# Chunked gated DeltaNet: one transposition for two heads' tokens, scales folded into the decayed products, and the first inverse by a subtraction

### What is the reference?

```python
q = chunks(q) * (dk ** -0.5); k = chunks(k); v = chunks(v)      # q, k L2-normalised
gc = jnp.cumsum(g, axis=-1)
decay = jnp.where(tril, jnp.exp(gc[..., :, None] - gc[..., None, :]), 0.0)
kk = jnp.einsum('bnhid,bnhjd->bnhij', k, k)
a_mat = jnp.where(strict, beta[..., None] * kk * decay, 0.0) + jnp.eye(L)
rhs = jnp.concatenate([v * beta[..., None], k * (beta * jnp.exp(gc))[..., None]], axis=-1)
sol = lax.linalg.triangular_solve(a_mat, rhs, lower=True, unit_diagonal=True)
u, w = sol[..., :dv], sol[..., dv:]
qk = jnp.einsum('bnhid,bnhjd->bnhij', q, k) * decay
k_dec = k * jnp.exp(gc[..., -1:] - gc)[..., None]
def step(s, inp):                                               # one chunk after the other
    v_new = u_c - w_c @ s
    o = qd_c @ s + qk_c @ v_new
    s = s * gl_c + k_dec_c.T @ v_new
```

### Which lines change?

- `turn`: eight matmuls per chunk, each turning one head's 128x64 block against the identity, become four transpositions of 128x128, each turning two heads at once. For this `c` is laid out chunk by chunk, so that the two heads' tokens lie side by side, and each group is loaded with one DMA per chunk, in runs of 64 tokens (256 bytes) instead of 256 tokens (1024 bytes), 128 tokens for group 0 and for the last group of two chunks.
- `x0`: the scale s = beta/|k|² is multiplied into k·k and k·q where the decay is, with two operations of 128x128 elements per chunk instead of one of 128x256. The first inverse is then identity minus the first level's mask product, made by one DVE subtraction (128x128, out of SBUF). Gone are the four matmuls of `x0`, POOL's product `S0`, and two DVE operations that read PSUM. The scale of k_dec joins its exponential (`ers`). `DD` changes halves: the subtraction gives the transpose, `x0t` turns it.
- The order: `sums` of the next group goes from `solve` to the end of `5b`, `cols` from the front of the next group's `pair` to `solve`.

```diff
-            for a, ts in ((0, TP), (P, 0)):
-                sp.dma_start(env.c0[:, :, a:a + P], env.proj[3 * AW:3 * AW + CONV, ts:ts + P].rearrange(
+            for a, ts in enumerate((TP, TP + 64, 0, 64)):
+                sp.dma_start(env.c0[:, a, :, :], env.proj[3 * AW:3 * AW + CONV, ts:ts + 64].rearrange(
...
         if g:
-            out["pair"].insert(0, ("grp", g, "cols"))
...
         if g + 1 < NG:
             out["2b"].append(("grp", g + 1, "decay"))
-            out["solve"].append(("grp", g + 1, "sums"))
+            out["5b"].append(("grp", g + 1, "sums"))
+            out["solve"].append(("grp", g + 1, "cols"))
...
-                ts = first_token(GROUPS[g][0])
-                w = L * len(GROUPS[g])
-                sp.dma_start(C[g % 2][:, :, 0:w], env.proj[3 * AW:3 * AW + CONV, ts:ts + w].rearrange(
-                    "(c p) t -> p c t", p=P)).then_inc(c_in[g % 2], 16)
+                for n in GROUPS[g]:
+                    ts = first_token(n)
+                    sp.dma_start(C[g % 2][:, slot(n), :, :], env.proj[3 * AW:3 * AW + CONV, ts:ts + L].rearrange(
+                        "(c p) t -> p c t", p=P)).then_inc(c_in[g % 2], 16)
...
-                elif s == "turn":                                   # POOL
-                    ins = pool.tensor_tensor(S0[k][:, :, :], bc(env.identc[:, :], 1, 2), bc(s_[:, n, :], 2, L), ALU.mult)
...
-                        ins = dve.tensor_scalar(negs[:, tiles, :], s_[:, tiles, :], -1.0, None, ALU.mult)
+                        ins = dve.tensor_tensor(ers[:, tiles, :], er[:, tiles, :], s_[:, tiles, :], ALU.mult)
...
-                        ins = dve.tensor_tensor(KQ[k][:, :, :, :], B[k][:, 0:256].rearrange("p (q a m) -> p q a m", q=2, a=2),
-                                                bc(E[n // 4 % 2][:, k, :, :], 2, 2), ALU.mult)
+                        wait(dve, "dve", "grp", n // 4, "cols")
+                        for p in range(2):
+                            ins = dve.scalar_tensor_tensor(
+                                out=KQ[k][:, p, :, :], in0=B[k][:, P * p:P * p + P].rearrange("p (a m) -> p a m", a=2),
+                                scalar=s_[:, n, p:p + 1], in1=bc(E[n // 4 % 2][:, k, p, :], 1, 2), op0=ALU.mult, op1=ALU.mult)
...
-                        ins = dve.tensor_tensor(kd[n % 8][:, :, :], pairs(B[k][:, 0:256]), bc(er[:, n, :], 2, P), ALU.mult)
+                        ins = dve.tensor_tensor(kd[n % 8][:, :, :], pairs(B[k][:, 0:256]), bc(ers[:, n, :], 2, P), ALU.mult)
                     elif s == "x0":
-                        wait(dve, "dve", "grp", n // 4, "cols")
-                        wait(dve, "pool", "prep", n, "turn")
+                        wait(dve, "pool", "prep", n, "pair")
...
-                        for p in range(2):
-                            ins = dve.scalar_tensor_tensor(out=DD[k][:, 0, p, :], in0=B[k][:, p * L:p * L + L],
-                                                           scalar=negs[:, n, p:p + 1], in1=S0[k][:, p, :],
-                                                           op0=ALU.mult, op1=ALU.add)
+                        ins = dve.tensor_tensor(DD[k][:, 1, :, :], bc(env.identc[:, :], 1, 2), M[k][:, 0, :, :], ALU.subtract)
...
                         for i in range(2):
-                            for x, p in XP:
+                            for p in range(2):
                                 a = (2 * i + p) * P
-                                ins = pe.matmul(b[half(x), a:a + P], Cn[:, 4 + 4 * i + 2 * p + x, tok(n)], env.ident[:, :],
-                                                start=True, stop=True)
-                    elif s == "x0":
-                        wait(pe, "dve", "prep", n, "turn")
-                        wait(pe, "pool", "prep", n, "turn")
-                        for x, p in XP:
-                            ins = pe.matmul(b[half(x), p * L:p * L + L], M[k][half(x), 0, p, :], S0[k][half(x), p, :],
-                                            start=True, stop=True)
+                                ins = pe.transpose(b[:, a:a + P], Cn[:, k, 4 + 4 * i + 2 * p:6 + 4 * i + 2 * p, :].rearrange("p x t -> p (x t)"),
+                                                   env.ident[:, :])
```

More of the change, by code:

```diff
@@ L727, in _ @@
             sp.wait_ge(saved, 16 * 6)
-            sp.wait_ge(env.c_in, 32)
+            sp.wait_ge(env.c_in, 64)
         @block.gpsimd
@@ L1148, in has @@
         if kind == "prep":
-            return {"pair": ("pe", "dve", "pool"), "turn": ("pe", "act", "dve", "pool"), "x0": ("pe", "dve"),
+            return {"pair": ("pe", "dve", "pool"), "turn": ("pe", "act", "dve"), "x0": ("dve",),
                     "x0t": ("pe", "act", "pool"), "solve": ("pe", "act")}.get(
@@ L1201, in at @@
             return nc.alloc_sbuf_tensor_at("d_" + name, shape, F32, offset=offset)
-        C = [env.c0, at("c1", [P, CC, 4 * L], env.c_at + 4 * CC * 4 * L)]
+        C = [env.c0, at("c1", [P, 4, CC, L], env.c_at + 4 * CC * 4 * L)]
         top = env.c_at + 2 * 4 * CC * 4 * L
         o = [at(f"o{i}", [P, 4, 2, P], top + i * 4096) for i in range(2)]
-        sq = [at(f"sq{i}", [P, HB, 4 * L], a) for i, a in enumerate((top + 2 * 4096, env.level_at))]
+        sq = [at(f"sq{i}", [P, 4, HB, L], a) for i, a in enumerate((top + 2 * 4096, env.level_at))]
         t1 = at("t1", [P, 2, 2, P], top + 3 * 4096)
@@ L1215, in stage_delta @@
         DD = [sb(f"dd{i}", [P, 2, 2, L]) for i in range(4)]
-        S0 = [sb(f"s0{i}", [P, 2, L]) for i in range(4)]
         kbe = [sb(f"kbe{i}", [P, 2, P]) for i in range(4)]
@@ L1230, in stage_delta @@
         vec = sb("vec", [P, 10, NC, 2])
-        eg, er, kn2, r2, s_, negs, nk, bq, ms, rso = (vec[:, i, :, :] for i in range(10))
+        eg, er, kn2, r2, s_, ers, nk, bq, ms, rso = (vec[:, i, :, :] for i in range(10))
         gm = sb("gm", [P, 96])
@@ L1267, in U_of, with head_c, landed @@
             return pairs(WU[n % 8][:, 256:512])
+        def head_c(n, c):
+            return chunk_c(n)[:, slot(n), c, :]
+        def landed(g):
+            return 16 * sum(len(GROUPS[i]) for i in range(2 - g % 2, g + 1, 2))
         def kind_of(n):
@@ L1329, in _ @@
                 if kind == "grp" and s == "sums":
-                    w = L * len(GROUPS[n])
-                    pool.wait_ge(c_in[n % 2], 16 * ((n + 1) // 2))
+                    m = len(GROUPS[n])
+                    pool.wait_ge(c_in[n % 2], landed(n))
                     wait(pool, "pe", "grp", n - 1, "sums")
                     for i in range(2):
-                        half_c = C[n % 2][:, 4 * i:4 * i + 4, 0:w]
-                        pool.tensor_tensor(sq[i][:, :, 0:w], half_c, half_c, ALU.mult).then_inc(sq_made, 1)
+                        half_c = C[n % 2][:, 0:m, 4 * i:4 * i + 4, :].rearrange("p m h t -> p m (h t)")
+                        pool.tensor_tensor(sq[i][:, 0:m, :, :].rearrange("p m h t -> p m (h t)"), half_c, half_c,
+                                           ALU.mult).then_inc(sq_made, 1)
                     continue
@@ L1372, in _ @@
                                              ALU.mult)
-                elif s == "turn":
[L1374 to L1377, removed]
-                    ins = pool.tensor_tensor(S0[k][:, :, :], bc(env.identc[:, :], 1, 2), bc(s_[:, n, :], 2, L), ALU.mult)
                 elif kind == "scan":
@@ L1388, in _ @@
                     pool.wait_ge(cleared, 4)
-                    pool.wait_ge(env.c_in, 32)
+                    pool.wait_ge(env.c_in, 64)
                     for x in range(2):
@@ L1394, in _ @@
                     for cc in range(2):
-                        src = C[0][:, 0:HB, L * cc:L * cc + L].rearrange("p h (f r t) -> p h f r t", f=2, r=2)
-                        for r in range(2):
-                            ins = pool.tensor_copy(Qm[:, :, cc, r, :, TS * r:TS * r + TS], src[:, :, :, r, :])
+                        for h in range(HB):
+                            src = head_c(cc, h).rearrange("p (f r t) -> p f r t", f=2, r=2)
+                            for r in range(2):
+                                ins = pool.tensor_copy(Qm[:, h, cc, r, :, TS * r:TS * r + TS], src[:, :, r, :])
                 else:
@@ L1430, in _ @@
                     elif s == "sums":
-                        act.wait_ge(env.c_in, 32)
+                        act.wait_ge(env.c_in, 64)
                         for i in range(2):
-                            act.activation(sq[i][:, :, 0:w], C[0][:, 4 * i:4 * i + 4, 0:w], ACT.Square).then_inc(sq_made, 1)
+                            act.activation(sq[i][:, :, :, :].rearrange("p m h t -> p m (h t)"),
+                                           C[0][:, :, 4 * i:4 * i + 4, :].rearrange("p m h t -> p m (h t)"), ACT.Square
+                                           ).then_inc(sq_made, 1)
                         continue
@@ L1453, in _ @@
                             wait(act, "pe", "prep", solved(n - 4), "solve")
```

(37 more changed lines are left out.)

### What did one profiled run look like?

How to read it: one execution, slowest core, us unless ns; L and a number is a source line. 1 busy time by engine, 2 the same in 40 slices (tenths; PEclk the granted TensorE clock), 3 DMA queues, 4 the chain that set the end, 5 groups by cost and what they waited for, 6 DMA issues and landing times. The chain is left out here.

```text
span 2028.7 us, 34282 instructions
## 1 busy us (share of the span) xinstructions
PE 1945.0 (96%) x14050; PEld 1759.9 (87%) x14050; DVE 746.8 (37%) x1482; ACT 634.4 (31%) x1283; POOL 590.6 (29%) x456
## 2 busy tenths in 40 slices
PE   7999999999998888899799999999999999999998
PEld 7899999999994566678699879999999999999997
DVE  5211777111125664565553182222222222222225
ACT  5101222100016664344443245222222222222222
POOL 3111111111132002543354144333333333333333
PEclk9999999999998998999899999999999999999999
DMA  4322223522227213131253232111111111111114
GB/s 119 108 89 88 76 88 118 209 88 88 88 97 238 92 64 84 44 96 39 62 158 105 104 125 88 47 43 42 42 42 42 42 42 42 42 42 42 42 60 169
DMA packets 159273, 169.22 MB, mean 83 GB/s; under 512 B 14187, under 2 KB 130043, under 8 KB 159150
## 3 DMA queue, kind: packets, MB, share of 16 engines
q1 hardware_dynamic: 152814, 141.52, 22.7%
q10 hardware_dynamic: 6336, 25.96, 3.2%
HBM read 126.84 MB, written 40.55 MB: 83 GB/s over the span
## 5 line engine op out<-in xcount | busy, mean ns | idle before, releaser
L2369 DVE TENSOR_TENSOR t_acc<-t_acc,t_B 128x512 f32<-128x512 f32 x252 | 173.3, 688 | 538.6 <-PE t_B L2475 538.6
L116 PE MATMUL i_ps<-x_hi,i_w_lo 128*128 128x384 f32 x1008 | 337.5, 335 | 0.0
L116 PE MATMUL i_ps<-x_hi,i_w_hi 128*128 128x384 f32 x1008 | 337.2, 335 | 0.0
L116 PE MATMUL i_ps<-x_lo,i_w_hi 128*128 128x384 f32 x1008 | 337.2, 335 | 0.0
L2462 PE MATMUL t_B<-t_merged_hi,t_wm_lo 128*128 128x384 f32 x768 | 256.9, 335 | 1.0 <-POOL t_wm_lo L2052 1.0
L2462 PE MATMUL t_B<-t_merged_lo,t_wm_hi 128*128 128x384 f32 x768 | 256.6, 334 | 0.0
L2462 PE MATMUL t_B<-t_merged_hi,t_wm_hi 128*128 128x384 f32 x768 | 256.6, 334 | 0.0
L106 POOL TENSOR_TENSOR i_w_lo<-i_w_raw,i_w_hi 128x1024 fp32r<-128x1024 f32 x44 | 105.4, 2395 | 433.4 <-ACT i_w_hi L101 433.4
L2052 POOL TENSOR_TENSOR t_wm_lo<-t_raw,t_wm_hi 128x1024 fp32r<-128x1024 f32 x49 | 118.8, 2425 | 295.9 <-ACT t_wm_hi L2127 295.9
L116 PEld LDWEIGHTS i_ps<-x_lo,i_w_hi 128*128 128x128 f32 x1008 | 189.8, 188 | 0.0
L116 PEld LDWEIGHTS i_ps<-x_hi,i_w_lo 128*128 128x128 f32 x1008 | 189.7, 188 | 0.0
(11 more groups left out here) (344 smaller groups left out, 3465.9 us busy)
## 6 DMA issues: line engine op xcount, KB each, us to landing
proj<-i_out ACTq DMA_DIRECT2D x44, 576.0 KB, 2.8
i_w_raw<-in_w_in SPq DMA_DIRECT2D x44, 512.0 KB, 3.9
t_raw<-in_w_up SPq DMA_DIRECT2D x32, 512.0 KB, 4.2
t_raw<-in_w_down SPq DMA_DIRECT2D x32, 512.0 KB, 3.6
t_gates<-proj SPq DMA_DIRECT2D x48, 192.0 KB, 2.7
a_k_cache<-in_cache_attn_k SPq DMA_DIRECT2D x8, 1024.0 KB, 6.1
a_v_cache<-in_cache_attn_v SPq DMA_DIRECT2D x8, 1024.0 KB, 5.3
d_c<-proj SPq DMA_DIRECT2D x3, 1536.0 KB, 7.6
```

Source lines behind the costliest of these rows:

```text
L116: last = pe.matmul(out, a[s][:, c, :], b[:, c, tokens], start=k == 0, stop=k == n - 1)
L2369: dve.tensor_tensor(a, a, B[(ND * j + d) % 4][:, :], ALU.add).then_inc(added, 1)
```

### What were the times without the change?

| | |
|---|---|
| median of 3 runs | 2030.17 us (2026.6 to 2032.75) |
| span of the profiled execution | 2028.7 us, mean granted TensorE clock 0.988 |
| busy: PE, PEld, DVE, ACT, POOL | 96%, 87%, 37%, 31%, 29% of the span |
| chain that ended last | PE 48% of the span, DVE 1%, the rest under 1% |
| PE busy, 860 to 880, 880 to 900, 900 to 920, 920 to 940 us | 18.42, 18.87, 17.84, 18.87 us of 20 |
| DVE busy in the same four | 10.22, 12.99, 10.57, 13.09 us |
| 1536 KB load of `c`, issue to landing, median | 7.6 us |

### What happened to the run time?

The kernel now needs 0.81% more time.

| | before | after |
|---|---|---|
| median, runs beside each other | 2031.46 us (4 runs) | 2047.3 us (4 runs) |
| ratio, 95% interval | | 1.0081, 1.0061 to 1.0100 |
| the same again, in one later series on another chip | 2033.17 us (11 runs) | 2050.02 us (6 runs), 1.0085, 1.0066 to 1.0104 |
| span of the profiled execution | 2028.7 us | 2046.6 us |
| delta stage, first load of `c` to the store of the state | 213.5 us | 231.0 us |

The change makes the kernel about 16 us slower. Of the 17.9 us between the two spans 17.5 us lie in the delta stage. There PE is busy for 188.2 us against 189.9 before, although over 14 us of its work are gone, since what is left ran for longer at the lower clock; and it is idle for 42.8 us against 23.6.

A forecast was written before the change was run, and what follows sets the result against it. PE's work bounds the delta stage first, but the PE, ACT, DVE, POOL round trip decides at group heads. A 3 to 4 us gain, less 2 to 3 us for later loads, gave 2028 us, range 2016 to 2040.

The forecast's parts named there:

- the likeliest outcome no change: Whole kernel: time within 0.3% of before, chance 0.44, against 0.31 for faster and 0.25 for slower.
- The work taken off PE, 13 us: Delta stage, PE: 6.3 us of x0 products go and turning falls from 17.2 to about 10 us.
- Most of it does not count: Group heads: the PE, ACT, DVE, POOL round trip decides, so most of PE's 13 us (0.65% if all counted) gains nothing.
- The making of the first inverse (x0) shrinks on DVE: Group heads, DVE: x0 falls from 1.62 to about 1 us; split decay product costs about 0.7 us more per group.
- 0.5 to 1 us gained per head: Net gain estimated for each group, 3 to 4 us over the delta stage.
- Sums at the end of 5b: Sums at about 915 us, 3.4 us of slack; a 13 us load makes PE wait about 1.5 us in each of two groups.
- Loads in 256-byte pieces: Loads of c in four times as many pieces: if landing takes 13 us instead of 8.3, 2 to 3 us lost.
- the strongest way to a slower kernel: 256-byte pieces double or triple landing, to 20 us; PE waits 5 to 8 us in two groups, time about 2040 us.

### Why was the prediction wrong?

The prediction was 2028 us, range 2016 to 2040, with the likeliest outcome no change. The measured ratio is 1.0081, 16 us slower. The main cause has two parts of about the same size: PE waits in group 0 for squares that stand in POOL's queue, and the new subtraction on DVE holds up the heads of the groups. A head is the stretch from a group's first k·k product to the first level of its inverse. After several of these waits the granted clock falls too.

**The first part: POOL's queue ahead of the squares of group 1.** The new order puts the sums of the next group's squares ahead of the solve. In group 0 POOL first scales the sample states (7.97 us) and then squares (4.19 us). In the kernel before the squares were done 0.3 us before PE came to the sums; now PE, which walks its list in order, comes to them before the solve and waits 4.45 + 1.12 us; the granted clock, 1.00 until 836 us, falls to 0.50 from 840 to 852 us, and four matmuls of the solve take 1.12 us instead of 0.66. From the first level of group 0's inverse to group 1 it is 41.4 us instead of 33.1, and 32.9 in a run where ACT made these squares. With the squares of group 1 made by ACT and nothing else altered, the kernel went from 1.0085 to 1.0039 of the time before; the new order alone on the kernel before, of the sums and of the roots behind them, made it 1.0045.

**The second part: the subtraction, on DVE.** Identity minus mask product reads two SBUF operands where the old operation read PSUM and one SBUF operand. Four of them took 3.31 us in group 0 and 2.06 us in group 1, where POOL worked through its mask products at the same time: the first of them started 0.29 us after one of POOL's products had started (804.78 and 804.49 us) and ended 0.15 us after that one had ended (805.90 and 805.75 us). In groups 2 and 3 four took 0.89 us, and there it was POOL that lost: its 128x512 product, started 0.16 us behind the subtraction, took 1.63 us instead of 1.04. The operations that they replaced took 1.62 us in each full group of the kernel before. The Trainium skill (GPSIMD Engine Reference, Key points) says that GpSimd "shares its SBUF interfaces with VectorE" and that they contend with DVE instructions that have two SBUF inputs; the trace agrees, with 0.83 us for each subtraction in group 0 against 0.22 in groups 2 and 3. With the subtraction made by POOL, as its own next step, the kernel went from 1.0085 to 1.0037 of the time before, and the first head from 11.3 to 8.2 us. That run shows that DVE was the wrong place for the subtraction. How much of the gain is the contention, and how much is that the subtraction no longer stands behind eight other operations of DVE, it does not show.

Point by point:

- *The work taken off PE, 13 us.* Right as a count of work: turning fell from 17.2 to 9.2 us, the x0 products, 6.3 us, are gone: 14.3 us. But PE's busy time in the stage fell by 1.7 us only, as the rest ran longer at the lower clock (the transposes of the first inverse 8.3 us instead of 5.7).
- *Most of it does not count, since the heads are bound by the round trip.* Half right. Products of the size of x0's, put back with nobody to read them, cost nothing that shows (1.0059 against 1.0085, intervals that overlap). But the turning stands ahead of the chain through ACT and DVE, and there the work does count: with ordinary matmuls in place of the transpositions, 3.84 us instead of 1.97 per group, the kernel was 8.5 us slower. The wide transposition is the good part of the change; alone on the kernel before it was not run.
- *The making of the first inverse (x0) shrinks on DVE from 1.62 to about 1 us a group; 0.5 to 1 us gained per head.* Wrong; this is one of the two steps that failed. The duration of an operation out of SBUF was taken without asking what POOL does at the time. DVE's share of x0 over the stage went from 7.3 to 8.5 us, its decay product from 7.6 to 10.0 us. In four of five heads the clock then fell as well (0.67 at 808 to 812, 0.50 at 864 to 868, 0.68 at 948 to 952, 0.57 at 988 to 992 us), which the sum had nowhere. Heads changed by +0.2, +3.9, −2.0, −0.5 and +1.9 us.
- *Sums at the end of 5b: 3.4 us of slack before the squares, a wait of 1 to 2 us in groups 2 and 3.* Wrong; the other step that failed. The slack was read from the end of group 2, where the squares of group 3 are all that POOL has to do. The case that decided was the end of group 0, with the squares of group 1, where POOL is full. In the three groups behind it PE waited not for POOL but 0.97 us each for DVE reading the PSUM bank that the sums share with the output's transposition, 2.9 us together. Two readings in this step were off as well, without deciding it: squares done at 911.89 us and sums at 915 leave 3.1 us and not 3.4, and the 8.3 us taken for the load's landing are POOL's idle time before the squares (8.5 us from the issue; the profile's median landing is 7.6).
- *Loads in 256-byte pieces, landing 13 us instead of 8.3, or up to 20 as the strongest way to a slower kernel.* Overrated. POOL started 10.6 and 10.2 us after the first issue, against 7.6 and 8.5 before, and nothing waited for it; split loads alone on the kernel before left the time at 0.9997. The Trainium skill (DMA: Bandwidth & Descriptors, Specifications) puts full rate at 512 bytes and more per transfer. The runs do not show that effect by itself: the four pieces are also issued one after the other, in the second case the last one 3.0 us after the first, and POOL started 7.2 us behind it.
- *Not seen:* in the new layout POOL copies the sample queries with 16 operations instead of 4, 2.47 us instead of 1.01, and PE waits 2.2 us there instead of 0.7.

What stays open: with the sums of all groups put back behind the solve the median fell by only 3.5 us, with those of group 1 alone by nothing that can be told from the spread, while ACT's squares gained 9. With all put back, the subtraction took 3.07 us in groups 2 and 3 instead of 0.89, and the roots followed the sums at once, so that PE waited for DVE's copy between them (2.6 us in five times); the new arithmetic with sums and roots both in their old places was not run. The two parts, 9 and 10 us, also add up to more than the whole 17. A likely reason, not shown, is that each wait also decides at which clock the next stretch runs, so that their sizes hold only one at a time: in the profiled runs of the two remedies, which were among the slow ones of their kernels, other stretches ran at half clock and the delta stage was as long as in the changed kernel. Both remedies in one kernel were not run.

### What carries over to other kernels?

Before an item is moved forward in a list that all engines share, look at the queue of every engine it needs, in every iteration and above all in the odd one (here the first group with its 8 us on POOL): the steady iteration shows slack that the odd one does not have. Here work taken from PE paid where it stood ahead of the chain that PE then waits for; where it stood beside that chain it turned into waiting, and a longer wait was followed by half clock. When an elementwise operation on DVE trades a PSUM operand for a second SBUF operand, price it beside POOL's work at that moment, not by its elements, and ask what stands ahead of it in DVE's own queue.

### What did the runs show that was not expected?

- DVE and POOL hold each other up, and not always the same one: a 128x128 f32 subtraction out of SBUF took 0.83 us (3.31 us for four) among POOL's products, and 0.22 us (0.89 for four) where POOL's own product took 1.63 us instead of 1.04. Beside a DVE mask product that reads two SBUF operands, POOL's 128x128 product took 0.91 us instead of 0.45.
- Full-width f32 transpositions (one record each) went at 1.97 us for 16, the same through ordinary matmuls (two records each) at 3.84 us: about half.
- Waits of PE of 4.45 and 1.12 us were followed by 12 us at a granted clock of 0.50 (840 to 852 us) in the changed kernel, though PE was busy throughout 844 to 852 us.
- With one kernel on one chip, times spread over 15 us (kernel before: 2026.19 to 2041.83 us), the slower ones at a lower mean clock (0.991 for the fastest, 0.981 for the slowest).
